# Both narrow copies ahead of scaling x, the gate bias added from PSUM, and the gate product behind the second value product

### What is the reference?

```python
p = (h @ w_in).astype(jnp.float32)
aq, ak, av, az, abeta, aa, bq, bk, bv, bg, blr = jnp.split(p, points, axis=-1)
qkv = jax.nn.silu(centred_conv_rows(jnp.concatenate([aq, ak, av], axis=-1), conv_w, n_rows))
...
beta = jax.nn.sigmoid(abeta)
g = -jnp.exp(a_log) * jax.nn.softplus(aa + dt_bias)
gk = jnp.einsum('blnr,nrk->nblk', blr, gla_w2)
gk = jax.nn.log_sigmoid(gk + gla_b) / GLA_NORMALIZER
```

### What was edited?

In every block the two narrow copies now stand ahead of scaling x, and each is followed by an addition of the gate bias that reads the product's PSUM bank; the signal that was the copy's is now the addition's. The one addition for both token halves, which read `small`, is gone, and with it one count of its semaphore in a block. In the chain blocks TensorE computes B1 before the gate product, and ScalarE takes B1's result before it works on the gates.

```diff
-        gates_before = lambda b: 6 * b + min(max(b - 1, 0), SLOTS)
+        gates_before = lambda b: 5 * b + min(max(b - 1, 0), SLOTS)
...
                 else:
+                    job(b, "B1")
                     turn_free(b, "G")
                     pe.wait_ge(w2_done, 2 * b)
                     for i in range(TB):
                         mm = pe.matmul(turn_bank(b, "G")[:, 256 * i:256 * i + 256], blrT[:, i * P:(i + 1) * P], w2sel[:, b % 2, :],
                                        start=True, stop=True)
                     mm.then_inc(turn_full, 1)
-                    job(b, "B1")
                 turn(b, "KT1", keys(1))
...
                 act.wait_ge(narrow_done, s_no(b, "S1"))
-                act.wait_ge(gate_v, gates_before(b) + 1)
                 act.activation(gate[:, 0, :, :], small[:, :, 0:8], ACT.Exp, scale=-1.0).then_inc(gate_a, 1)
...
                 to_rec(b, "B0", recb[:, 0, R_BV:R_BV + 512])
+
+                if b not in (0, OWN):
+                    to_rec(b, "B1", recb[:, 1, R_BV:R_BV + 512])
 
                 for name in [n for n in turns(b) if n[0] == "G"]:
...
-                to_rec(b, "B1", recb[:, 1, R_BV:R_BV + 512])
+                if b in (0, OWN):
+                    to_rec(b, "B1", recb[:, 1, R_BV:R_BV + 512])
...
-                    dve.tensor_copy(small[:, i, :], acc(b, f"S{i}")[:, 256:304]).then_inc(narrow_done, 1)
-
-                narrow(0)
-                if b == 0:
-                    narrow(1)
+                    dve.tensor_copy(small[:, i, :], acc(b, f"S{i}")[:, 256:304])
+                    ins = dve.tensor_tensor(gate[:, 1, i, :], acc(b, f"S{i}")[:, 264:272], dtb[:, :], ALU.add)
+                    ins.then_inc(narrow_done, 1)
+
+                for i in range(TB):
+                    narrow(i)
                 if b < OWN:
                     scale_x(b + 1)
-                if b:
-                    narrow(1)
                 if b == OWN:
                     rest_w(4)
-                dve.wait_ge(narrow_done, 2 * b + 2)
-                dve.tensor_tensor(gate[:, 1, :, :], small[:, :, 8:16], rows(dtb[:, :], TB), ALU.add).then_inc(gate_v, 1)
                 dve.wait_ge(turn_full, turn_no(b, "LR"))
```

More of the change, by code:

```diff
@@ L981, in _ @@
                 dve.tensor_scalar(gate[:, 0, :, :], gate[:, 0, :, :], 1.0, None, ALU.add).then_inc(gate_v, 1)
+                dve.wait_ge(gate_v, g0 + 1)
+                dve.reciprocal(gate[:, 0, :, :], gate[:, 0, :, :]).then_inc(gate_v, 1)
                 dve.wait_ge(gate_v, g0 + 2)
-                dve.reciprocal(gate[:, 0, :, :], gate[:, 0, :, :]).then_inc(gate_v, 1)
-                dve.wait_ge(gate_v, g0 + 3)
                 dve.tensor_scalar(pairs(0), by_dir(gate[:, 0, :, :]), -1.0, None, ALU.mult).then_inc(gate_v, 1)
@@ L987, in _ @@
                 dve.scalar_tensor_tensor(out=gate[:, 1, :, :], in0=gate[:, 1, :, :], scalar=0.0, in1=gate[:, 2, :, :], op0=ALU.max, op1=ALU.add).then_inc(gate_v, 1)
-                dve.wait_ge(gate_v, g0 + 5)
+                dve.wait_ge(gate_v, g0 + 4)
                 for i in range(TB):
@@ L995, in _ @@
                 if chain:
-                    dve.wait_ge(gate_v, g0 + 6)
+                    dve.wait_ge(gate_v, g0 + 5)
                     dve.copy_predicated(recb[:, :, R_GT:R_GT + 8], rows(sel[:, SEL_DIR + slot(b):SEL_DIR + slot(b) + 1].broadcast_to([P, 8]), TB),
```

### Where does the old version spend its time?

The page is one execution under the profiler, slowest core; times in us unless marked ns, Lnnn a source line. Parts: engine busy times, 40 slices in busy tenths (PEclk is TensorE's granted clock), DMA queues, the critical chain, the costliest instruction groups (busy, mean ns, idle before and its releaser), DMA issues. The chain is left out here.

```text
span 1065.7 us, 18802 instructions; the slowest of 8 cores (1059.5 to 1065.7 us)
## 1 busy us (share of the span) xinstructions
PE 966.6 (91%) x7140; PEld 852.4 (80%) x7140; DVE 658.4 (62%) x1356; ACT 505.0 (47%) x1094; POOL 297.2 (28%) x385
## 2 busy tenths in 40 slices
PE   3698999999999999998888989798898979999996
PEld 0396989989898898988777978676776469999995
DVE  1586567575666757435797777766576455545554
ACT  1536244352534425156635988685523344444442
POOL 0161505324150432204106826785520000000000
PEclk9999999999999999999998999999898989999998
DMA  8933444626255352738844543112063714545531
GB/s 281 327 104 115 133 119 131 207 57 193 70 179 154 110 194 66 240 110 264 220 107 125 162 139 102 60 61 61 21 218 122 233 39 178 178 178 180 186 129 40
DMA packets 56107, 154.38 MB, mean 145 GB/s; under 512 B 6705, under 2 KB 34129, under 8 KB 47698
## 3 DMA queue, kind: packets, MB, share of 16 engines
q1 hardware_dynamic: 56018, 153.18, 45.2%
HBM read 123.92 MB, written 29.25 MB: 144 GB/s over the span
## 5 line engine op out<-in xcount | busy, mean ns | idle before, releaser
L520 PE MATMUL acc<-h_hi_r,first_r 128*128 128x256 f32 x640 | 120.1, 288 | 6.5 <-DVE h_lo_r L808 6.0
L684 ACT ACTIVATE ytmp<-ytmp 128x512 f32<-128x512 f32 x38 | 24.0, 633 | 182.8 <-DVE ytmp L889 182.6
L520 PEld LDWEIGHTS acc<-h_hi_r,first_r 128*128 128x128 f32 x640 | 102.3, 195 | 6.9 <-DVE h_lo_r L808 6.1
L529 PE MATMUL acc<-w_hi_r,h_hi_r 128*128 128x512 f32 (+1 forms) x296 | 105.2, 355 | 0.0
L2772 PE MATMUL ga<-h_hi,gu_hi 128*128 128x256 f32 x352 | 100.9, 287 | 4.0 <-DVE h_lo_r L2930 4.0
L529 PE MATMUL acc<-w_hi_r,h_lo_r 128*128 128x512 f32 (+1 forms) x296 | 103.2, 349 | 0.0
L529 PE MATMUL acc<-w_lo_r,h_hi_r 128*128 128x512 f32 (+1 forms) x296 | 102.9, 348 | 0.0
L2772 PE MATMUL ga<-h_lo_r,gu_hi 128*128 128x256 f32 x352 | 100.8, 286 | 0.0
L2772 PE MATMUL ga<-h_hi,first_r 128*128 128x256 f32 x352 | 100.8, 286 | 0.0
L1040 POOL TENSOR_TENSOR sq<-ytmp 128x512 f32<-128x512 f32 x20 | 24.3, 1215 | 263.1 <-ACT ytmp L684 263.1
L520 PE MATMUL acc<-h_lo_r,first_r 128*128 128x256 f32 x320 | 91.5, 286 | 0.0
(11 more groups left out here) (380 smaller groups left out, 2521.1 us busy)
## 6 DMA issues: line engine op xcount, KB each, us to landing
records<-recb SPq DMA_DIRECT2D x9, 2832.0 KB, 16.2
first<-w_gate_up SPq DMA_DIRECT2D x22, 1024.0 KB, 6.2
mod_w<-w_mod_rest SPq DMA_DIRECT2D x128, 128.0 KB, 2.2
wd<-w_down SPq DMA_DIRECT2D x22, 512.0 KB, 3.9
w_lo<-w_piece SPq DMA_DIRECT2D x4, 2048.0 KB, 14.5
xt<-x_chain_t SPq DMA_DIRECT2D x7, 1024.0 KB, 8.4
rin_even<-records SPq DMA_DIRECT2D x12, 512.0 KB, 3.6
first<-records SPq DMA_DIRECT2D x22, 256.0 KB, 5.3
```

The source lines that it names most:

```text
L520: mm = pe.matmul(a[:, c * BT:(c + 1) * BT], w[:, k, at], h[:, k, :], start=k == 0 and n == 0, stop=k == KD - 1 and n == 2)
L529: mm = pe.matmul(a[:, 0:GROUP_COLS[g]], h[:, k, tok], w[:, k, :], start=k == 0 and n == 0, stop=k == KD - 1 and n == 2)
L684: act.activation(y, y, ACT.Silu).then_inc(silu_done, 1)
```

### What were the times without the change?

| | us |
|---|---|
| time, median of 2 runs | 1075.66 (1069.36 and 1081.96) |
| time of the profiled execution | 1067.5 |
| its span, slowest core (core 4) | 1065.7 |
| spans of the 8 cores | 1059.5 to 1065.7 |
| TensorE busy | 966.6 (91%) |
| VectorE busy | 658.4 (62%) |
| ScalarE busy | 505.0 (47%) |
| GpSimd busy | 297.2 (28%) |
| 71 to 500 us (about the projection): span, TensorE busy | 429.0, 417.8 |
| 210 to 256 us (one chain block): TensorE, VectorE, ScalarE, GpSimd busy | 45.2, 30.8, 19.4, 13.7 |

### What happened to the run time?

New time over old: 1.0064, so slower.

The changed kernel took 1076.78 us against 1069.83 us before (medians of 43 and 42 runs). The ratio is 1.0064, with a 95% interval of 1.0048 to 1.0081: slower by about 6.8 us (1069.83 x 0.0064). In some executions of either kernel, the profiled one of the changed kernel among them (its cores 6 and 7, 0.942 and 0.938 over the span), cores of one die show a lower granted clock and the time is longer: the ratio leaves the clearly longer of them out, and the traces are read in cores without it.

A forecast was written before the change was run, and what follows sets the result against it. TensorE, nearly never idle in the projection, was taken as the bound, so only its waits count: 7 x 1.1 + 8 x 0.2 - 2.7 = +6.6 us on 1069.4, likeliest 1076 us, range 1067 to 1085.

The forecast's parts named there:

- gate product's wait goes: Chain blocks: TensorE's 0.39 us wait for VectorE's copy of the turned values vanishes behind B1, -2.7 us over 7 blocks.
- VectorE's scaling falls behind GpSimd's: Chain blocks: front scaling begins near 271.0 instead of 269.33, after GpSimd's has begun, and ends near 272.8.
- TensorE waits for it at KT0: Chain blocks: KT0's transposes wait 1.1 us for the bank that ScalarE's copy of VT0 frees, 7 x 1.1 us.
- ScalarE is late by 1.7 us: Chain blocks: ScalarE forms h 1.7 us later, so its copy of VT0 ends near 279.8 instead of 278.06.
- LR is turned later: The 8 blocks behind block 0: LR turned about 0.2 us later, as the addition precedes its signal, 8 x 0.2 us.
- Block 0 shows that very wait: Block 0, kernel before: both copies already precede the scaling, and the same KT0 wait shows there, 2.17 us.
- The sum: Whole projection: 7 x 1.1 + 8 x 0.2 - 2.7 = +6.6 us on the quicker run of 1069.4.
- The rival: Chain blocks: scalings run side by side, ScalarE catches up before copying VT0; -2.7 + 1.6, about 1068 us; no separate chance.

### Why was the prediction right?

The forecast was 1076 us, 6.6 us above 1069.4. It said that the gate product's wait goes, that VectorE's scaling falls behind GpSimd's, that ScalarE's copy of the turned values VT0 is late by that, that TensorE waits for it at KT0's transposes (the turned keys, which need the bank that the copy frees), and that LR (the turn of the narrow columns) comes a little later. The time came to 1076.78 us, with a ratio of 1.0064 (0.64% of 1069.83 is 6.8 us). Core 1 is read below; the rows that the forecast was worked out from are of core 4.

**The main cause** is the order of the two narrow copies against the scaling of x in the chain blocks. The second copy waits for the end of the product S1, so VectorE's scaling starts behind GpSimd's, ScalarE forms h later, and its copy of VT0 frees the bank of KT0 too late. With the second copy put back behind the scaling, and all else of the change kept, the kernel took 1065.62 us, ratio 0.9974 (0.9959 to 0.9989) to the kernel before, against 1.0064 with the change whole. In its trace the wait at KT0 stands in block 0 only, 0.8 us; in the changed kernel it was 11.1 us over eight blocks, 9.0 of them in the seven chain blocks (both core 1).

**The gate product's wait goes behind B1: right, but the move is not what removes it here.** Its 2.7 us in seven chain blocks (core 1; 3.4 in core 4) are gone; 2.7 was forecast. With the copies in their new order and the gate product put back ahead of B1 it waited for nothing either, since the late transposes ahead of it end after its source is ready. In that order the move was worth something else: without it the kernel took 1079.77 us, by a lower clock (below). The wait is the move's own gain only where the copies keep their old order.

**VectorE's scaling falls behind GpSimd's: right.** It was to end 2.2 us after the second narrow copy's start (the copy of S1's columns), and ended 2.24 us after it (273.86 less 271.62). With GpSimd's scaling made to wait for VectorE's, VectorE's took 1.22 us again instead of 2.04. The Trainium skill, page "SBUF — State Buffer", section "Who interferes with whom", says that a VectorE instruction with two SBUF inputs and a GpSimd instruction that reads SBUF lock each other out, whichever starts first; by that rule the two scalings take turns, and the traces agree in both orders (GpSimd's took 3.41 us behind VectorE's, VectorE's 2.04 behind GpSimd's, against 2.38 and 1.22 in front). The same section of the Trainium skill says that an instruction with at most one SBUF input, outside the modes that use two ports, does not contend with GpSimd. The additions that read PSUM agree: one took 0.16 us while GpSimd's scaling ran, where the old addition from SBUF took 1.97. The prediction gave that gain no weight, as TensorE did not wait for the old addition; its own worth was not timed. With both the additions from PSUM and the gate product's new place, but the copies in their old order, the kernel was 0.26% quicker than before.

**ScalarE is late by 1.7 us: right.** From the second narrow copy's start to the forming of h it was 0.52 us before (271.12 less 270.60 in core 4, the same in core 1) and 2.28 after (273.90 less 271.62), 1.76 later.

**TensorE waits for it at KT0: right in place, slightly small.** 1.1 us a block was forecast, 1.3 measured: 9.0 us in seven blocks instead of 7.7. The forecast's own two times (the copy ends near 279.8, KT0 began near 278.5) give 1.3; 1.1 comes out only if the 0.2 us by which LR is later is taken off, which it does not say. With that copy moved ahead of ScalarE's casts of h, and the scaling as late as in the changed kernel, the wait was gone and the projection was 11.6 us shorter (387.2 to 375.6 us from the first LR to the last, median of cores 0 to 5; some 3 us of that in core 0 are the clock around block 0), so this bank is where the time is lost.

**LR is turned later: too large.** The 0.2 us in each of 8 blocks (1.6 us) measured 0.6 us in all (5.4 to 6.0). The addition reads PSUM without waiting for the copy: it started 0.13 us behind the copy's start (271.62 and 271.75) and ended at 271.91, 0.08 us after the copy's end.

**Block 0 shows that very wait: wrong.** The forecast took the wait of 2.17 us in block 0 of the kernel before as the same chain, because both copies stand ahead of the scaling there. But the order of the copies does not bind in that block. Timeline of the kernel before, core 4, VectorE and GpSimd, block 0:

```profile
79.87 0.32 DVE L942 COPY small<-acc 128x48 f32<-128x48 f32 x2
81.91 1.23 DVE L790 TENSOR_TENSOR xt<-xt,h_lo 128x1024 f32<-128x1024 f32 x1 [1.72 <-ACT h_lo L630]
...
81.95 3.44 POOL L1030 TENSOR_TENSOR xt<-xt,h_lo 128x1024 f32<-128x1024 f32 x1 [4.43 <-ACT h_lo L630]
```

The copies ended at 80.19 us, VectorE then waited 1.72 us for ScalarE, and its scaling stood ahead of GpSimd's and took 1.23 us, not 2.04. What block 0 has in common with the changed chain blocks is only the last link, ScalarE's copy of VT0 coming after the casts of h when TensorE already wants the bank: with that copy ahead of the casts the wait in block 0 was gone too. The forecast sum used no figure of block 0, so its time does not rest on this.

**The sum.** In core 1 the chain blocks and LR give 9.0 + 0.6 - 2.7 = 6.9 us beside 6.8 us measured from the first LR to the last. The two sizes that were off, +1.3 at KT0 and -1.0 at LR, nearly cancelled: that the total came so close was luck, and the chain was not. Other cores show how far it carries: from the first LR to the last the growth was 6.0 us (core 4) to 8.9 us (core 0). TensorE's waits there grew by 5.4 to 7.7 us, and in cores 0, 2 and 3 its busy time grew by another 2.3 us, since the clock around block 0 was low for longer. Whether the change has a part in that is open: such stretches stand around block 0 in every kernel here, in other cores each time. The rival, in which the two scalings run side by side, fell with the 2.04 us.

### What carries over to other kernels?

Before moving a small operation ahead of a large one on the same engine, look at what the small one waits for: here a copy of 0.2 us carried the end of a whole TensorE job with it and held back a scaling that could have begun 1.4 us earlier (GpSimd's, which waits for the same value, began at 270.40 us, VectorE's at 271.82). Where two engines take turns, losing the first turn costs what is left of the other's instruction, and the engine that pays may be a third one, through a bank that is freed late. If one block already has the new order, as block 0 did here, it is a tempting experiment, but read the rows around its wait too: here it had the same wait (2.17 us) without the same cause, for VectorE's scaling was ahead of GpSimd's in it.

### What was unexpected of the hardware?

**The clock fell behind a wait that short matmuls followed.** With the gate product put back ahead of B1 (and the late copy of VT0 kept), the kernel took 1079.77 us, slower than the changed kernel, although the gate product waited for nothing. TensorE stood idle 1.29 us, then ran four transposes and four gate matmuls of 33 rows; behind them the granted clock showed 0.50, the 1.2 GHz level, and matmuls started 0.44 us apart instead of 0.23. That happened in two or three chain blocks of each of the eight cores. It happened in no chain block of cores 0 to 5 of the changed kernel, where the wait is as long but a whole product of 1024 channels stands between the transposes and the gate matmuls, and in none of the kernel before, where the gate matmuls follow the transposes but the only wait there is 0.4 us (at most 1.0). No run varied the length of the wait by itself.

**Whoever waits its turn loses a little less than the other's time.** VectorE's scaling took 1.22 us in front and ended 1.08 us after GpSimd's end when it stood behind (273.86 less 272.78); GpSimd's took 2.38 in front and 2.2 after VectorE's end behind. About 0.15 us of each passes during the wait.
